# Depthwise convolution in eight 64x32 corners of the array, in two halves around the out projection

**Profile.** How to read it: one execution, slowest core, us unless ns; L and a number is a source line. 1 busy time by engine, 2 the same in 40 slices (tenths; PEclk the granted TensorE clock), 3 DMA queues, 4 the chain that set the end, 5 groups by cost and what they waited for, 6 DMA issues and landing times.

```text
span 2192.0 us, 42497 instructions; the slowest of 8 cores (2177.2 to 2192.0 us)
## 1 busy us (share of the span) xinstructions
PE 2095.7 (96%) x14052; PEld 963.8 (44%) x14052; DVE 1514.0 (69%) x2371; ACT 1016.7 (46%) x1871; POOL 914.4 (42%) x1271
## 2 busy tenths in 40 slices
PE   6699999999889999999999999999999999999994
PEld 2244444444434444444444444444444444444442
DVE  2476666786667666778676677666667866666775
ACT  2354444554445444455434555444455544445552
POOL 1234544453533454445344344344334434433443
PEclk9899999999999999999999999999999999999996
DMA  9866456455636655645898434453444434344232
GB/s 157 172 157 149 108 136 136 124 131 141 126 82 157 156 111 126 137 128 145 185 172 186 122 109 126 120 135 90 125 122 110 124 120 123 103 125 121 93 111 64
DMA packets 209447, 283.07 MB, mean 129 GB/s; under 512 B 94224, under 2 KB 162192, under 8 KB 205392
## 3 DMA queue, kind: packets, MB, share of 16 engines
q1 hardware_dynamic: 191920, 229.24, 39.1%
q0 software_dynamic: 17312, 51.12, 14.4%
HBM read 140.20 MB, written 85.54 MB: 103 GB/s over the span
## 4 chain that ended last, share of the span: by engine, by line
PE 89%; SPq 3%; DMA 3%; DVE 2%; issue 1%; POOL 1%; ACT 0%; DVEq 0%; POOLq 0%; ACTq 0%
PE pb L339 48%; PE pb L430 19%; PE pb L372 10%; PE pb L351 10%; SPq L1021 2%; PE pb L414 1%; DMA w_gb<-wb 1%; SPq L1011 1%; DMA Sb<-a2T 1%; PE pb L381 1%; DMA w_ga<-wb 1%; DVE yT L663 0%; DVE xres L669 0%; DVE cT L783 0%; DVE csq L758 0%
## 5 line engine op out<-in xcount | busy, mean ns | idle before, releaser
L430 PE MATMUL pb<-w_o,yT 128*128 128x512 bf16 (+1 forms) x2080 | 461.6, 383 | 14.1 <-DVE yT L663 14.1
L683 DVE SCALAR_TENSOR_TENSOR xres<-xres,pb 128x512 f32<-128x512 f32 (+1 forms) x260 | 173.2, 685 | 350.2 <-PE pb L430 350.2
L492 ACT ACTIVATE nt_a<-xres 128x512 bf16<-128x512 f32 (+1 forms) x260 | 162.6, 626 | 359.8 <-DVE xres L683 359.3
L430 PEld LDWEIGHTS pb<-w_o,yT 128*128 128x128 bf16 (+1 forms) x2080 | 205.5, 99 | 264.2 <-issue 23.9
L914 POOL TENSOR_TENSOR tT<-tT,tmpa 128x512 f32<-128x512 f32 x128 | 181.9, 1451 | 328.1 <-ACT tmpa L575 328.1
L879 POOL TENSOR_TENSOR psc<-pst 128x2 f32<-128x2 f32 (+1 forms) x130 | 85.2, 656 | 530.2 <-ACT nt_a L492 529.9
L372 PE MATMUL pb<-Sb,Wst 128*32 128x512 bf16 (+1 forms) x4352 | 235.8, 375 | 20.4 <-DMA Sb<-a2T 20.4
L339 PE MATMUL pb<-xT,w_bg 128*128 128x512 bf16 (+1 forms) x1088 | 233.1, 373 | 16.9 <-DMA w_bg<-wb 16.8
L339 PE MATMUL pb<-xT,w_bv 128*128 128x512 bf16 (+1 forms) x1088 | 232.5, 372 | 14.4 <-DVE csq L793 13.5
L513 ACT ACTIVATE sgb<-pb 128x512 f32<-128x512 f32 x128 | 76.4, 597 | 363.1 <-PE pb L339 363.1
L339 PE MATMUL pb<-xT,w_ga 128*128 128x512 bf16 (+1 forms) x1088 | 228.7, 368 | 6.1 <-ACT vn L553 3.3
(11 more groups left out here) (102 smaller groups left out, 2566.7 us busy)
## 6 DMA issues: line engine op xcount, KB each, us to landing
Sb<-a2T SPq DMA_DIRECT2D x512, 135.0 KB, 3.7
xres<-xp SPq DMA_DIRECT2D x64, 512.0 KB, 7.7
x1f<-xres SPq DMA_DIRECT2D x64, 512.0 KB, 2.8
xres<-x1f SPq DMA_DIRECT2D x64, 512.0 KB, 6.2
yp<-xres SPq DMA_DIRECT2D x64, 512.0 KB, 2.8
x1b<-xres POOLq DMA_DIRECT2D x64, 256.0 KB, 4.8
xT<-xpT POOLq DMA_DIRECT2D x15, 1024.0 KB, 9.7
w_o<-wb POOLq DMA_DIRECT2D x4, 1024.0 KB, 25.2
```

What stands on the lines that cost most here:

```text
L430: ins = e.matmul(bank(key)[:un.pt, :], lhsT=yT[:, k, 128 * j:128 * j + un.pt], rhs=W["o0" if n2 == 0 else "o1"][:, k, :], start=(k == 0), ...
L492: e.activation(out=junk[:PT, n2, :], in_=xres[j][:PT, 512 * n2:512 * n2 + 512], func=AF.Square, accum_out=pst[:PT, j, 1, n2:n2 + 1]).then_ ...
L683: e.scalar_tensor_tensor(out=xres[j][:PT, 512 * n2:512 * n2 + 512], in0=xres[j][:PT, 512 * n2:512 * n2 + 512], scalar=ALPHA, in1=bank(key) ...
```

**Starting point.**

- measured time: 2195.45 us
- span of the profiled execution: 2192.0 us (cores 2177.2 to 2192.0)
- PE busy: 2095.7 us, 96%
- DVE busy: 1514.0 us, 69%
- ACT busy: 1016.7 us, 46%
- POOL busy: 914.4 us, 42%
- chain that ended last: PE 89%, SyncE's queue 3%, DMA 3%, DVE 2%
- of it, by line: L339 48%, L430 19%, L372 10%, L351 10%
- transfers Sb<-a2T: 512 large ones of 135.0 KB, 3.7 us from issue to landing

**Reference program.**

```python
def layer(x, conv_hist, w_in, ..., b_conv_w, b_conv_b, b_ln_g, b_ln_b, w_out, post_ln_g, post_ln_b):
    h = x @ w_in                                   # 1024 -> 3072
    u, v, ga, bv, bg, gb = split(h, 6 blocks of 512)
    v = layer_norm(gelu(v), a_ln_g, a_ln_b)
    y_a = gelu(u) * spatial_gating(v, a_ws, a_bias) * silu(ga)   # 128-position chunks, 8 heads
    a = bv * sigmoid(bg)
    c = causal depthwise conv(a, width 31) + b_conv_b            # 512 channels
    y_b = silu(layer_norm(c, b_ln_g, b_ln_b)) * silu(gb)
    y = concat([y_a, y_b]) @ w_out                 # 1024 -> 1024
    return layer_norm(ALPHA * x + y, post_ln_g, post_ln_b)
# two layers; x_prompt 32 x 2048 x 1024, x_sample 16 x 32 x 1024 with a cached history of 30 rows;
# the last 30 conv input rows per layer and the normalised v of the sample are outputs too
```

**Patch.** Channels are now laid out in groups of 16, and time is split into even and odd positions: `a2T` holds two phases of 256 positions. A matmul contracts 64 rows (2 phases x 2 shifts x 16 channels) and makes 32 columns (2 output phases x 16 channels) over 256 positions, in one of eight corners of the array. A prompt unit has 256 such matmuls instead of 128. The copy into `Sb` is 32 transfers of 16 partitions, one run of 1087 elements per partition, on two semaphores for its halves. The convolution output has the phases apart, so 16 new transfers (`sp_unshuffle`) copy `cT` to `cU`, and `dve_yb` reads `cU` and has moved: it stood at the end of its unit and now stands behind `dve_bv` of the next. The weights of gb and of the out projection are permuted on the host so that channels match. TensorE and ScalarE now alternate half an out projection with half a convolution.

```diff
         if not v_first:
+            for part in range(2):
+                for i in range(4 * part, 4 * part + 4):
+                    pb.add((n - 1, "out", i), "D")
+                for m in range(2 * part, 2 * part + 2):
+                    pb.add((n, "conv", CONV_ORDER[m]), "A")
...
+        a2T = sb("a2T", [128, 2, 4, 272], BF16)
+        Sb = sb("Sb", [128, 16, 272], BF16)
...
+        def pe_conv(e, un, parts=(0, 1)):
+            n, TH = un.n, un.T // 2
...
+            for q in range(2 * parts[0], 2 * parts[-1] + 2):
+                if q % 2 == 0:
+                    for R in range(2):
+                        pe_free(e, (n, "conv", 2 * R + q // 2))
+                    e.wait_ge(s_sb[q // 2], SB[n + 1])
+                c0 = (q % 2) * TH
+                for i in range(8):
+                    for R in range(2):
+                        rows = slice(64 * R, 64 * R + 64)
+                        for j in range(4):
+                            g = 4 * q + j
+                            out = bank((n, "conv", 2 * R + q // 2))[32 * j:32 * j + 32, c0:c0 + TH]
...
+                                rhs = Sb[rows, g, 2 * i:2 * i + TH]
+                            ins = e.matmul(out, lhsT=Wst[rows, g, i, :], rhs=rhs, start=(i == 0), stop=(i == 7),
+                                           tile_position=(64 * R, 32 * j))
...
                 if n:
-                    pe_out(e, units[n - 1])
...
-                        pe_conv(e, un)
+                        for part in range(2):
+                            pe_out(e, units[n - 1], range(2 * part, 2 * part + 2))
+                            pe_conv(e, un, (part,))
                         pe_v(e, un)
...
         def dve_yb(e, un):
             n, T = un.n, un.T
+            e.wait_ge(s_un, 256 * (n + 1))
             for m in range(4):
-                e.wait_ge(s_cs, 4 * n + m + 1)
-                e.tensor_tensor(out=yT[:, 4 + m, 0:T], in0=cT[:, m, 0:T], in1=b_gb(un, m), op=ALU.mult).then_inc(s_yb, 1)
+                e.tensor_tensor(out=by_phase(yT[:, 4 + m, 0:T]), in0=cU[:, 0:4 * T].rearrange("p (o m t) -> p m o t", o=2, m=4)[:, m], in1=by_phase(b_gb(un, m)),
+                                op=ALU.mult).then_inc(s_yb, 1)
...
         def act_conv ...
-                e.activation(out=cT[:, m, 0:T], in_=bank(key)[:, 0:T], func=AF.Identity, bias=cbc(l, m), scale=1.0)
-                e.activation(out=csq[:, m, 0:T], in_=bank(key)[:, 0:T], func=AF.Square, bias=cbc(l, m),
-                             scale=1.0).then_inc(s_ev["A"], 1)
+                for h in range(2):
+                    t = slice(h * TH, h * TH + TH)
+                    e.activation(out=cb(un, r)[:, t], in_=bank(key)[:, t], func=AF.Identity, bias=cvc(l, 0, r, h), scale=1.0)
+                    ins = e.activation(out=csq[:, r, t], in_=bank(key)[:, t], func=AF.Square, bias=cvc(l, 0, r, h), scale=1.0)
...
         def sp_shuffle(e, un):
-            for s in range(4):
-                for q in range(4):
-                    e.dma_start(out=Sb[32 * s:32 * s + 32, :, 0:ncol].rearrange("p (m f) c -> p m f c", f=4)[:, :, q, :],
-                                in_=a2T[32 * q:32 * q + 32, :, s:s + ncol]).then_inc(s_sb, 16)
+            for q in range(4):
+                for R in range(2):
+                    b0 = 16 * (4 * R + q)
+                    for o in range(2):
+                        src = a2T[b0:b0 + 16, o].rearrange("p m c -> p (m c)")
+                        for d in range(2):
+                            p0 = 64 * R + 32 * d + 16 * o
+                            dst = Sb[p0:p0 + 16, 4 * q:4 * q + 4, :].rearrange("p m c -> p (m c)")
+                            e.dma_start(out=dst[:, 0:1087], in_=src[:, d:d + 1087]).then_inc(s_sb[q // 2], 16)
+
+        def sp_unshuffle(e, un):
+            n, T = un.n, un.T
+            if n:
+                e.wait_ge(s_yb, 4 * n)
+            for rr in range(2):
+                e.wait_ge(s_cs, 4 * n + 2 * rr + 2)
+                for j in range(4):
+                    for o in range(2):
+                        b0, p0 = 16 * (2 * j + rr), 32 * j + 16 * o
+                        e.dma_start(out=cU[b0:b0 + 16, 2 * o * T:2 * (o + 1) * T],
+                                    in_=cT[p0:p0 + 16, 2 * rr * T:2 * (rr + 1) * T]).then_inc(s_un, 16)
```

More of the change, by code:

```diff
@@ L134, in ring_sample @@
             for m in range(cnt):
-                pb.add((n, kind, m), "D" if kind == "sgu" else "A")
+                pb.add((n, kind, CONV_ORDER[m] if kind == "conv" else m), "D" if kind == "sgu" else "A")
         pb.add((n, "mean", 0), "A")
@@ L149, in build_nc @@
             pb.add((n, "gb", m), "A")
-        if n:
+        v_first = n == 0 or units[n - 1].sample
+        if n and v_first:
             ring_out(units[n - 1])
-        v_first = n == 0 or units[n - 1].sample
         if v_first:
@@ L155, in build_nc @@
                 pb.add((n, "v", j), "A")
-        if n:
+        if n and v_first:
             for m in range(4):
-                pb.add((n, "conv", m), "A")
+                pb.add((n, "conv", CONV_ORDER[m]), "A")
         if not v_first:
+            for part in range(2):
+                for i in range(4 * part, 4 * part + 4):
+                    pb.add((n - 1, "out", i), "D")
+                for m in range(2 * part, 2 * part + 2):
+                    pb.add((n, "conv", CONV_ORDER[m]), "A")
             for j in range(un.nj):
@@ L215, in build_nc @@
         s_hist = sem("hist")
-        s_sb = sem("sb")
+        s_sb = [sem(f"sb{h}") for h in range(2)]
+        s_un = sem("un")
+        s_ones = sem("ones")
         s_al = sem("al")
@@ L308, in build_nc, with a2seg, cb, halves @@
         bank = lambda key: banks[pb.buf(key)]
[L310 to L313, removed]
+        def a2seg(un):
+            a = a2T[:].rearrange("p o m c -> p (o m) c")
+            return a[:, :, 0:64].rearrange("p g (s c) -> p g s c", c=32) if un.sample else a[:, :, 0:271].unsqueeze(2)
+        def cb(un, r):
+            return cT[:, r * un.T:(r + 1) * un.T]
+        def halves(ap):
+            return ap.rearrange("p (h t) -> p h t", h=2)
+        def by_phase(ap):
+            return ap.rearrange("p (q o) -> p o q", o=2)
         def xT_ready(n):
@@ L353, in pe_v @@
                 ins.then_inc(s_grp, 1)
-        def pe_conv(e, un):
-            a2v, Sv = views(un)
-            if un.n % LU == 0:
+        def pe_conv(e, un, parts=(0, 1)):
+            n, TH = un.n, un.T // 2
+            if n % LU == 0:
                 e.wait_ge(s_wst, un.layer + 1)
[L359 to L374, removed]
@@ new lines, in pe_conv @@
+            for q in range(2 * parts[0], 2 * parts[-1] + 2):
[10 more added lines that the diff above has]
+                            out = bank((n, "conv", 2 * R + q // 2))[32 * j:32 * j + 32, c0:c0 + TH]
+                            if un.sample:
+                                out = out.rearrange("p (s c) -> p s c", c=16)
+                                rhs = Sb[rows, g, 2 * i:2 * i + 64].rearrange("p (s c) -> p s c", c=32)[:, :, 0:16]
+                            else:
+                                rhs = Sb[rows, g, 2 * i:2 * i + TH]
+                            ins = e.matmul(out, lhsT=Wst[rows, g, i, :], rhs=rhs, start=(i == 0), stop=(i == 7),
+                                           tile_position=(64 * R, 32 * j))
+                        if i == 7 and q % 2:
+                            ins.then_inc(s_grp, 1)
@@ L424, in pe_out @@
             e.wait_ge(s_yb, 4 * un.n + 4)
-            for j in range(un.nj):
+            for j in js:
                 for n2 in range(2):
@@ L447, in pe_program @@
                     pe_in_block(e, un, "ga")
-                    pe_out(e, units[n - 1])
+                    pe_out(e, units[n - 1], range(units[n - 1].nj))
                     pe_conv(e, un)
@@ L453, in pe_program @@
                 if n:
-                    pe_out(e, units[n - 1])
                     if units[n - 1].sample:
+                        pe_out(e, units[n - 1], range(1))
                         pe_v(e, un)
@@ L473, in pe_program, with act_out @@
                 pe_sgu(e, un)
-            pe_out(e, units[-1])
+            pe_out(e, units[-1], range(units[-1].nj))
         def act_cs(e, un):
[L478 to L484, removed]
+            n, l, TH = un.n, un.layer, un.T // 2
+            for r in range(4):
+                e.wait_ge(s_cn, 8 * n + 2 * r + 2)
+                for h in range(2):
+                    c = cb(un, r)[:, h * TH:h * TH + TH]
+                    ins = e.activation(out=c, in_=c, func=AF.Silu, scale=cvc(l, 1, r, h), bias=cvc(l, 2, r, h))
+                ins.then_inc(s_cs, 1)
+        def act_out(e, un, js):
             n, PT = un.n, un.pt
-            for j in range(un.nj):
+            for j in js:
                 for n2 in range(2):
@@ L507, in act_gb @@
             n, T = un.n, un.T
-            if n and not un.sample:
-                e.wait_ge(s_yb, 4 * n)
```

(82 more changed lines are left out.)

84 lines of the change are left out of this document (51 added, 33 removed).

**After the run.** Change in run time: +6.1%.

The changed kernel takes 2331.58 us (median of 4 runs) where the kernel before takes 2195.01 us beside it: a ratio of 1.061 with a 95% interval of 1.0581 to 1.0638, so 6% slower where 4% faster was forecast. The profiled execution took 2326.1 us on its slowest core (the cores span 2297.3 to 2326.1 us).

What follows compares the result with a forecast made beforehand. TensorE, 96% busy, was taken to bound the kernel: 2195 - 105 (convolution) + 6 (waits) + 8 (last unit's copy back) + 3 (sample units) = 2107 us, range 2082 to 2150.

Steps and rivals of the forecast that it cites:

- The convolution in eight corners: Prompt unit's convolution on TensorE: 256 matmuls, 3.5 us at the old rate, taken as 3.8 us with array changes, from 7.1.
- The forecast's 54 ns per matmul of the four strips: TensorE's convolution before the change: 128 matmuls in 7.1 us, 54 ns each for 512 positions.
- A transfer with one run per partition: Copy into Sb: 335 ns per issue instead of 606; first 16 of 32 need about 6 us and 3.7 to land.
- its forecast need at 1323.3 us: First half convolution's start, 1316.3 + 7.0; its half of the input copy was expected landed at 1320.3 us.
- the 105 us that the convolution was to give back: Saving on TensorE's convolution: about 3.3 us in each of 32 prompt units.
- The second copy: Copy back in the last unit, on its path: 16 issues of 0.34 us and a landing, 8 us added.
- 0.2 us of waits per unit: Allowance for waits in each unit, 6 us in all.
- The gate product takes 3 to 5 us: Product with the gate, behind bv with GpSimd idle: 3 to 5 us for four instead of 6.6, ready about when out projection starts.
- The strongest way to slower: Corners no faster than strips, convolution stays 7 us; gate product or copies cost TensorE 1.5 us each unit; slower 0.07.
- the chance of 0.07: Probability given to the changed kernel being slower; faster had 0.91, within 0.2% had 0.02.
- the 2260 us named there: Whole kernel's time if corners gain nothing and TensorE is held up 1.5 us per unit: 2195 + 17 + 48.

**Why the prediction was wrong.**

The main cause: the change replaces 16 transfers per unit by 48 small ones, all issued one after the other on SyncE's queue at about 0.59 us each (0.63 to 0.68 us with the gaps between them), so that the copies of the convolution's input and of its output come after TensorE needs them. With half as many transfers and the same bytes in every copy the kernel took 2167.3 us instead of 2331.6; with the copy of the output left out and the copy of the input in 16 wide transfers it took 2121.7 us, against 2195 before the change. And the unchanged kernel with nothing but its 16 transfers split into 32 took 2398.0 us.

- **The convolution in eight corners takes about 3.8 us instead of 7.1.** This held: 128 matmuls of 64 rows, 32 columns and 256 positions took 1.95 us, 15.2 ns each, and with the waits gone the two halves filled 2 x 1.87 us of the timeline. The issue of small matmuls did not bind at this rate. The forecast's 54 ns per matmul of the four strips is 55 ns by its row (7.09 us / 128), which changes nothing.
- **A transfer with one run per partition is issued in 0.34 us, so 16 are out after 6 us.** This is the step that failed. It was read from stores of 128 partitions into the chip's memory (335 ns). Copies from SBUF to SBUF had medians of 574 to 589 ns with one run on 16 partitions, 575 to 591 ns with one run on 32, and 596 to 606 ns with broken runs; run lengths and widths hardly mattered, the number of transfers did. 32 took 21.9 us, and TensorE waited 1.5 us and 1.7 us for the two halves in a typical unit of layer 1, 65.2 us in all against 20.4 us before. The row of the kernel's own copies would have shown it: 16 of them took 10.94 us from 1310.57 us on. At that pace and with the same landing of 3.7 us the first half is there at 1325.2 us, 1.9 us after its forecast need at 1323.3 us, and the second at 1336.2 us, where half a convolution (1.9 us) and half an out projection (7.0 us) after 1325.2 us it is needed at 1334.1: 2.1 us more. By this estimate 4 us of waits in each of 32 units, 128 us, outweigh the 105 us that the convolution was to give back.
- **The second copy, from the convolution's output back to channel order, costs only the 8 us at the end.** This failed too, and by more: TensorE waited 112.7 us for the gate product that needs it, against 14.1 us before. Its 16 issues take 10.0 to 10.6 us in series behind ScalarE's Silu, and the forecast gave them no time in any unit but the last; in the layer 0 unit of the profile the last of them then met the load of the next input, which held the DMA engines at 95%, and landed 8.5 us after issue. Eight transfers with the same bytes were out in 4.96 us, ahead of that load, and those waits vanished from the ordinary units of layer 0. At the end of the kernel the wait before the last out projection rose from 10.1 to 20.8 us, 11 us where 8 were allowed. The chain that ended last shows the coupling: copy of the output, transposing load (4.2 us), copy of the input, each behind the other on one queue.
- **0.2 us of waits per unit.** Even with the late copies gone (the kernel at 2121.7 us) an ordinary unit waits about 0.6 us for ScalarE before its first input block. In the changed kernel the waits were far larger, and many of them had a second price. After a wait of 3.91 us for the gate product the granted clock was 0.50 (1.2 GHz) for 5 us and half an out projection took 9.56 us instead of 7.07; after a wait of 2.16 us for the convolution's input half a convolution took 3.79 us instead of 1.95. Other waits of the same length, one of 3.92 us among them, were followed by matmuls at full speed, and what decides between them stays open. TensorE's busy time was 2043.9 us with the waits and 2003.4 us without them, 40 us for the same matmuls; the mean granted clock rose from 0.951 to 0.981.
- **Nothing was said of the instruction stream.** TensorE stopped for 2.6 to 3.8 us inside a half convolution in every second unit of layer 1, each time four matmuls later, with a packet of the instruction queue moved in each; all such stops together took 37.1 us. With the same matmuls and the copy of the input in 16 wide transfers they took 10.2 us; with the copy of the output left out instead they took 46.5 us; and in the unchanged kernel with its 16 transfers split into 32 there was none. So the stops in the ordinary units came where small matmuls and 32 transfers of the input met. The Trainium skill ("Runtime: NRT & Kernel Launch", Instruction fetch mechanics) says that instructions are refilled in blocks while the current one runs, at a cost that is "mostly hidden". The runs agree where the input comes in 16 transfers and do not where it comes in 32 (10.2 and 37.1 us), if these stops are refills, which the packets suggest and no run proves. That a refill is held up by the transfers themselves, and not by the waits that keep TensorE from running ahead, was not separated.
- **The gate product takes 3 to 5 us for four behind the input block.** It took 2.6 us, 0.73 us each, where it had been 1.7 us each beside GpSimd's products; it was its input that came late.

Against the kernel before, the profiled span grew by 134 us: 99 us more of waits for the gate product, 45 us more for the convolution's input and 37 us of stops, less 52 us of busy time, leave 5 us for smaller waits. The account also closes between the changed kernel and the one at 2121.7 us: 99 us of waits for the gate product, 49 us of waits for the convolution's input, 27 us of stops, 40 us of busy time at the lower clock, less 12 us more of a small wait for ScalarE in front of the next unit, are 203 us of the 206 us between the two spans. The predicted 2107 us comes near the kernel without the transfers' lateness, but that kernel also lacks the copy of the output; in it an ordinary unit takes 61.4 us against 63.9 before, 2.5 us less where the forecast had 3.1.

The strongest way to slower had a first half that did not come (eight corners no faster than four strips) and a second half of the right kind (the gate product or the copies hold TensorE up, by 1.5 us in each unit), at too low a price. At 1.5 us per unit the second half alone would have left the kernel near 2155 us, faster than before; the measured time lies about 225 us above the forecast, 7 us for each of 32 units, in longer waits, stops and a lower clock. So the chance of 0.07 was too low because these costs were left out or priced too small, and the 2260 us named there came nearer to the outcome than any other figure partly by a term that did not occur.

**What to carry to other kernels.**

Price the issue of a transfer from the row of the same kind of transfer (here SBUF to SBUF, 0.59 us, or 0.68 us in a long series) and multiply by their number on that queue; then lay the whole queue, with its stores, loads and transposes, beside the moment at which each piece is needed. When a faster array stage is bought with more transfers, first ask whether the queue has the time: 16 more small ones alone turned 2195 us into 2398 us. A wait of TensorE can cost more than its length, since the matmuls after it may run at half the clock: waits of 3.91 and 4.37 us were followed by blocks 2.5 and 2.7 us longer, though not every wait of that length was. Whether a second queue for one of the two copies would have kept the gain was not tried.

**What the runs showed of the hardware.**

- The issue time of a copy from SBUF to SBUF on SyncE's queue was 574 to 606 ns (medians) for 34 to 135 KB, 16 or 32 partitions, one run or several per partition. A store of 128 partitions by 4 KB took 326 to 335 ns of the same queue. What makes the difference was not tried.
- The Trainium skill ("DMA: Bandwidth & Descriptors", Issuing engines are not separate DMA queues) says of the sequencer's time to initiate a transfer that it is "usually small relative to the DMA itself". Here it was not small: 0.59 us of the 2.0 us from issue to landing, and in a series of 32 it was nearly all of the 24 us.
- Eight corners of 64 rows by 32 columns ran side by side: 15.2 ns per matmul of 256 positions, where four strips of 32 columns needed 55 ns for 512. Changing between the full array and the corners twice more per unit cost about 0.1 us: out projection and convolution filled 17.75 us of the timeline, of which the convolution's two halves are 2 x 1.87 us, and the undivided out projection filled 13.9 us before.
- Leaving out the copy of the output won 112 us, widening the copy of the input won 96 us, and both together 210 us. That they add up is in part chance: without the copy of the output the waits for the convolution's input rose in layer 0 from 11.7 to 33.3 us, as they had stood behind the waits for the gate product, and fell in layer 1 from 53.5 to 39.8 us, as that copy could start 5.8 us ahead of the out projection instead of 4.2.
